# Starting the operand buffers of the dense products at multiples of 1024 bytes

## The chip, the cores and the metric

The kernel runs on one core of one Trainium2 chip. The metric is the device time of one execution in microseconds; the kernel before takes 3093.85 us (median of three runs). Engine names follow the profile: PE is TensorE's matmuls, PEld its weight loads, DVE VectorE, ACT ScalarE, POOL GpSimd, SP the engine that issues the DMAs.

## The reference

One layer of a hybrid decoder on 2048 tokens of width 1024, in float32:

```python
h = rms_norm(x, norm_mix)
proj = h @ w_in                                   # 1024 -> 2944 padded columns
o_a = gated linear attention(...)                 # small products only
o_b = gated recurrence(...)
o_c = dilated attention(...)
x = x + concat([o_a, o_b, o_c]) @ w_out           # 1024 -> 1024
h = rms_norm(x, norm_ffn)
up = causal_dwconv(h @ ffn_w_up, conv_w, conv_b)  # 1024 -> 2 * 2816, three taps
u_val, u_gate = split(up)
x = x + (gelu(u_gate) * u_val) @ ffn_w_down       # 2816 -> 1024
out = rms_norm(x, norm_final)
```

The four dense products (`w_in`, `w_out`, `ffn_w_up`, `ffn_w_down`) are nearly all of the arithmetic.

## The kernel before

The program runs six functions one behind the other: `input_projection` (tiles named `ip_`), `dilated_attention` (`at_`), `gated_linear_attention` (`gl_`), `recurrent_and_patterns` (`lr_`, `cb_`), `output_projection` (`op_`) and `conv_ffn` (`ff_`). Each has its own on-chip tiles and gives them back at its end. Everything is transposed: channels lie on the 128 partitions, tokens along the free dimension.

A dense product is made by the helper `product` (lines 35 to 46). Each operand is split into a high and a low part of type F32R (a 4-byte type), and for each slice of 128 input channels three matmuls add to one PSUM bank: high by high (line 43), high weights by low input (line 44), low weights by high input (line 45). In each, the weights are a 128x128 tile that is loaded first, and the moving operand is 512 tokens, 2048 bytes on every partition.

`conv_ffn` walks the 2048 tokens in two halves of 1024 and the 2816 channels in 22 pairs g (128 value channels with 128 gate channels). For each pair TensorE runs `up(g + 1)`, 4 banks of 8 slices and so 96 matmuls that read `h_hi` and `h_lo`, and then `down(g)`, 16 banks of one slice and so 48 matmuls that read `a_hi` and `a_lo`. DVE meanwhile takes the banks of `up` into `u` (`to_u`, line 2145), adds the banks of `down` to `x2` (`add_down`, line 2173), convolves `u` into `y` with ACT's help (`taps`, line 2062; `convolve`, line 2156) and splits the gated result into `a_hi` and `a_lo` (lines 2071 and 2166). At the end of each half the last pair's convolution has nothing beside it but the banks of the pair before it.

On-chip tiles are placed one behind the other in the order of their allocation, at steps of 32 bytes. The first free byte on each partition is 16512, that is 16 x 1024 + 128. `ffn_rstd` (8192 bytes) is allocated ahead of `output_projection` and outlives it. `conv_ffn` allocates `u` (2 rows of 2 + 1024 elements, 8208 bytes) ahead of `y`, `a_hi` and `a_lo`. All order between engines is by semaphores, written out by hand; SP issues all DMAs.

Of the kernel before, what the change touches and what calls it, by code (L numbers as in the profile page):

```python
# [7 lines left out]
F32 = mybir.dt.float32  # L8
F32R = mybir.dt.float32r
BF16 = mybir.dt.bfloat16  # L10
# [4 lines left out]
P = 128  # L15
# [1591 lines left out]
HALF = S // HALVES  # L1607
HB = HALF // NB
TAPS = 3
# [213 lines left out]
def conv_ffn(nc, x2_t, slabs, w_down, conv, gains, rstd, out_t):  # L1823
# [3 lines left out]
    with ExitStack() as ctx:  # L1827
# [3 lines left out]
        def sb(name, shape, dt=F32):  # L1831
            return ctx.enter_context(nc.sbuf_tensor("ff_" + name, shape, dt))
# [11 lines left out]
        dn_raw = sb("dn_raw", [P, D])  # L1844
        dn_hi = sb("dn_hi", [P, 2, D], F32R)
        dn_lo = sb("dn_lo", [P, 2, D], F32R)
        u = sb("u", [P, 2, TAPS - 1 + HALF])
        y = sb("y", [P, 2, HALF])
        a_hi = sb("a_hi", [P, 2, HALF], F32R)
        a_lo = sb("a_lo", [P, 2, HALF], F32R)  # L1850
# [4 lines left out]
        squares = sb("squares", [P, 2, NB])  # L1855
        gain = sb("gain", [P, 2, KT])
        ones = sb("ones", [P, P])
        eps = sb("eps", [P, 1])
        banks = [ctx.enter_context(nc.psum_tensor(f"ff_bank{i}", [P, NB], F32)) for i in range(8)]

# [446 lines left out]
def program(nc, t, out_t):  # L2307
    proj_t = nc.dram_tensor("proj_t", [TILES, P, S], F32, kind="Internal").ap()
    o_scratch = nc.dram_tensor("o_scratch", [len(DILATIONS), S, ROW], F32, kind="Internal").ap()
    mix_t = nc.dram_tensor("mix_t", [KT, P, S], F32, kind="Internal").ap()  # L2310
    input_projection(nc, t["x_t"], t["norm_mix"], t["w_in"], proj_t)
    dilated_attention(nc, proj_t, t["rope"], t["rotate"], t["masks"].bitcast(BF16), t["ident"], t["ident_bf"].bitcast(BF16), t["head_scales"], o_scratch)
    gated_linear_attention(nc, proj_t, t["gla_w_gate"], t["gla_b_gate"], t["starts"], t["causal"], t["ident"], t["gla_norm"], mix_t)
    recurrent_and_patterns(nc, proj_t, t["lru"], t["lru_w"], o_scratch, t["ident"], t["swa_norm"], mix_t)
    x2_t = nc.dram_tensor("x2_t", [P, KT, S], F32, kind="Internal").ap()
    with ExitStack() as ctx:

        rstd = ctx.enter_context(nc.sbuf_tensor("ffn_rstd", [P, S], F32))
        output_projection(nc, mix_t, t["x_t"], t["slabs"], rstd, x2_t)
        conv_ffn(nc, x2_t, t["slabs"], t["w_down"], t["conv"], t["gains"], rstd, out_t)  # L2320
# [57 lines left out]
```

## Time and profile before

| what | before |
|---|---|
| median of three runs | 3093.85 us (3091.38 to 3094.89) |
| span of the profiled execution | 3093.8 us |
| PE busy | 2735.2 us, 88% of the span, 12904 matmuls |
| DVE busy | 1802.4 us, 58% |
| ACT busy | 835.6 us, 27% |
| POOL busy | 671.2 us, 22% |
| mean granted TensorE clock | 0.918 of full speed |

The profiled execution took as long as the median of the runs, so durations of the trace can be summed against the median as they stand. A matmul's own duration in the trace (some 0.39 us) covers its whole way through the array, and consecutive matmuls overlap; what a matmul costs is read from the distance between two starts. A granted clock of 1.00 is TensorE at 2.4 GHz, 0.50 is 1.2 GHz.

### The profile page before, as it was taken

To read this page: it belongs to the slowest core of one execution; us is meant where nothing else is said; L and a number is where in the kernel's file an instruction comes from. 1 tells how busy PE (TensorE), PEld (TensorE's weight loads), DVE (VectorE), ACT (ScalarE), POOL (GpSimd) and SP (SyncE) were. 2 spreads that over 40 slices of the span, in tenths; PEclk is the share of its full clock that TensorE was granted. 3 is DMA by queue.
4 is the path that set the end of the run, shared out by engine and by line. 5 is a ranking of instruction groups with operands and counts; after the bars stand their busy time and mean duration, and the time that the engine had idled before them with its cause. 6 is when DMAs were issued, how large, how long until landed. Compare 5 with 4: busy or idle time off the path is not lost.

```text
span 3093.8 us, 35880 instructions
## 1 busy us (share of the span) xinstructions
PE 2735.2 (88%) x12904; PEld 2210.8 (71%) x12904; DVE 1802.4 (58%) x2200; ACT 835.6 (27%) x1159; POOL 671.2 (22%) x441
## 2 busy tenths in 40 slices
PE   7999999599985873179799999999979999999996
PEld 5888887299973551158578888888857888888884
DVE  7211111655564447933266776776776777776776
ACT  5000000166673425132122222222232222222212
POOL 3100000412320204512242122122131112122110
PEclk9999999799995556589899999999989999999998
DMA  4212121400013005254231111111124111111101
GB/s 150 85 68 75 71 75 54 179 27 29 29 37 123 27 2 172 85 207 157 101 152 48 41 54 47 41 58 44 41 96 150 41 41 61 41 41 61 41 28 55
DMA packets 90238, 226.64 MB, mean 73 GB/s; under 512 B 13680, under 2 KB 26752, under 8 KB 81728
## 3 DMA queue, kind: packets, MB, share of 16 engines
q1 hardware_dynamic: 90176, 225.85, 20.4%
q8 instruction: 34, 0.56, 0.1%
q14 instruction: 28, 0.23, 0.0%
HBM read 166.81 MB, written 59.02 MB: 73 GB/s over the span
## 4 chain that ended last, share of the span: by engine, by line
PE 47%; DVE 2%; POOL 1%; ACT 0%; issue 0%; DMA 0%; DVEq 0%; SPq 0%; ACTq 0%; POOLq 0%
PE ff_bank L43 16%; PE ff_bank L45 15%; PE ff_bank L44 15%; PE ff_bank L2281 1%; POOL ff_h_lo L1994 0%; DVE ff_h_lo L2136 0%; DVE ff_x L2181 0%; DVE ff_x L2173 0%; DVE ff_y L2156 0%; POOL ff_up_raw L1987 0%; DVE ff_out_rstd L2177 0%; DMA ff_gain<-in_gains 0%; ACT ff_up_hi L2042 0%; ACT ff_y L2062 0%; DVE ff_dn_lo L2130 0%
## 5 line engine op out<-in xcount | busy, mean ns | idle before, releaser
L43 PE MATMUL ff_bank<-ff_h_hi,ff_up_hi 128*128 128x512 f32 x1408 | 551.7, 392 | 26.3 <-POOL ff_h_lo L1994 26.3
L45 PE MATMUL ff_bank<-ff_h_hi,ff_up_lo 128*128 128x512 f32 x1408 | 550.1, 391 | 0.0
L44 PE MATMUL ff_bank<-ff_h_lo,ff_up_hi 128*128 128x512 f32 x1408 | 549.7, 390 | 0.0
L2173 DVE TENSOR_TENSOR ff_x<-ff_bank,ff_x 128x512 f32<-128x512 f32 x704 | 483.6, 691 | 23.7 <-PE ff_bank L45 17.7
L43 PEld LDWEIGHTS ff_bank<-ff_h_hi,ff_up_hi 128*128 128x128 f32 x1408 | 265.4, 189 | 83.0 <-issue 20.5
L43 PE MATMUL ff_bank<-ff_a_hi,ff_dn_hi 128*128 128x512 f32 x704 | 288.5, 410 | 27.4 <-DVE ff_x L2173 27.4
L2145 DVE TENSOR_TENSOR ff_u<-ff_bank,ffn_rstd 128x512 f32<-128x512 f32 x176 | 117.3, 687 | 334.0 <-PE ff_bank L45 333.9
L2003 POOL COPY ff_conv_now<-ff_conv_all 128x8 f32 (+1 forms) x44 | 130.6, 2967 | 830.5 <-DVE ff_y L2156 808.3
L43 PE MATMUL ip_bank<-ip_x_hi,ip_w_hi 128*128 128x512 f32 x736 | 290.9, 395 | 21.2 <-DVE ip_x_lo L255 17.3
L45 PEld LDWEIGHTS ff_bank<-ff_h_hi,ff_up_lo 128*128 128x128 f32 x1408 | 265.3, 188 | 56.4
L44 PEld LDWEIGHTS ff_bank<-ff_h_lo,ff_up_hi 128*128 128x128 f32 x1408 | 265.5, 189 | 56.1 <-issue 0.2
L44 PE MATMUL ip_bank<-ip_x_lo,ip_w_hi 128*128 128x512 f32 x736 | 288.7, 392 | 0.0
L45 PE MATMUL ip_bank<-ip_x_hi,ip_w_lo 128*128 128x512 f32 x736 | 288.6, 392 | 0.0
L44 PE MATMUL ff_bank<-ff_a_lo,ff_dn_hi 128*128 128x512 f32 x704 | 280.5, 398 | 0.0
L45 PE MATMUL ff_bank<-ff_a_hi,ff_dn_lo 128*128 128x512 f32 x704 | 280.5, 398 | 0.0
L266 DVE TENSOR_TENSOR ip_staged<-ip_bank,ip_rstd 128x512 f32<-128x512 f32 x92 | 63.2, 691 | 362.8 <-PE ip_bank L45 362.7
L2062 ACT ACTIVATE ff_y<-ff_u,ff_conv_now 128x1024 f32<-128x1024 f32 x88 | 104.6, 1237 | 526.4 <-DVE ff_u L2145 526.4
L2156 DVE SCALAR_TENSOR_TENSOR ff_y<-ff_u,ff_conv_now,ff_y 128x1024 f32<-128x1024 f32 x176 | 214.0, 1277 | 9.8 <-ACT ff_y L2062 9.8
L1987 POOL TENSOR_TENSOR ff_up_raw<-ff_up_raw,ff_gain 128x2048 f32<-128x2048 f32 x44 | 159.1, 3615 | 158.6 <-DMA ff_up_raw<-in_slabs 153.7
L43 PEld LDWEIGHTS ff_bank<-ff_a_hi,ff_dn_hi 128*128 128x128 f32 x704 | 133.7, 190 | 64.3 <-DVE ff_x L2173 29.5
L2067 ACT ACTIVATE ff_y<-ff_y 128x1024 f32<-128x1024 f32 x44 | 46.8, 1063 | 482.8 <-DVE ff_y L2156 482.8
L43 PEld LDWEIGHTS ip_bank<-ip_x_hi,ip_w_hi 128*128 128x128 f32 x736 | 139.6, 190 | 52.4 <-issue 11.6
(229 smaller groups left out, 4371.2 us busy)
## 6 DMA issues: line engine op xcount, KB each, us to landing
ff_up_raw<-in_slabs SPq DMA_DIRECT2D x44, 1024.0 KB, 4.8
proj_t<-ip_staged SPq DMA_DIRECT2D x92, 256.0 KB, 2.3
ff_dn_raw<-in_w_down SPq DMA_DIRECT2D x44, 512.0 KB, 3.2
ip_w_raw<-in_w_in SPq DMA_DIRECT2D x23, 512.0 KB, 3.3
o_scratch<-at_o_sb SPq DMA_DIRECT2D x48, 198.0 KB, 1.9
cb_rows<-o_scratch SPq DMA_DIRECT2D x24, 396.0 KB, 4.2
at_qkv<-proj_t SPq DMA_DIRECT2D x3, 3072.0 KB, 10.2
op_mix_in<-mix_t SPq DMA_DIRECT2D x32, 256.0 KB, 6.6
```

What stands on the lines that cost most here:

```text
L43: pe.matmul(out, w_hi[k], x_hi[k], start=(k == 0), stop=False)
L44: pe.matmul(out, w_hi[k], x_lo[k], start=False, stop=False)
L45: last = pe.matmul(out, w_lo[k], x_hi[k], start=False, stop=(k == n - 1))
L266: dve.tensor_tensor(staged[:, bank % 2, :], banks[bank][:, :], rstd[:, blk(b)], ALU.mult).then_inc(bank_free, 1)
L1987: pool.tensor_tensor(up_raw[:, :, :], up_raw[:, :, :], gain[:, 0, :].unsqueeze(2).to_broadcast([P, KT, 2 * P]), ALU.mult).then_inc(up_scal ...
L2003: pool.tensor_copy(conv_now[:, j, :, :], conv_all[:, bass.ds(e, 1), :, :].rearrange("p o a t -> p (o a) t")).then_inc(conv_w_ready, 1)
L2062: act.activation(y[:, a, :], u[:, a, TAPS - 1:], ACT.Identity, bias=conv_now[:, j, a, TAPS:TAPS + 1], scale=conv_now[:, j, a, TAPS - 1:TAP ...
L2067: act.activation(y[:, 1, :], y[:, 1, :], ACT.Gelu_apprx_tanh).then_inc(gelu_ready, 1)
L2145: dve.tensor_tensor(u[:, a, TAPS - 1 + b * NB:TAPS - 1 + (b + 1) * NB], banks[q][:, :], rstd[:, in_half(half, b)], ALU.mult).then_inc(move ...
L2156: dve.scalar_tensor_tensor(out=y[:, a, :], in0=u[:, a, tap:tap + HALF], scalar=conv_now[:, j, a, tap:tap + 1], in1=y[:, a, :], op0=ALU.mul ...
L2173: dve.tensor_tensor(at, banks[4 + m % 4][:, :], at, ALU.add).then_inc(dn_added, 1)
L2281: pe.matmul(banks[2 + m // KT][:, :], ones[:, :], squares[:, m % 2, :], start=(k == 0), stop=(k == KT - 1)).then_inc(square_used, 1)
```

## The change

Two edits. `u` is allocated near the end of `conv_ffn`'s tiles instead of ahead of `y`, `a_hi` and `a_lo`; and a tile `pad_to_1k` of 224 floats (896 bytes per partition), which nothing reads or writes, is allocated ahead of all six functions, so that the first tile of each of them begins at byte 17408, that is 17 x 1024.

```diff
@@ conv_ffn
         dn_hi = sb("dn_hi", [P, 2, D], F32R)
         dn_lo = sb("dn_lo", [P, 2, D], F32R)
-        u = sb("u", [P, 2, TAPS - 1 + HALF])
         y = sb("y", [P, 2, HALF])
         a_hi = sb("a_hi", [P, 2, HALF], F32R)
         a_lo = sb("a_lo", [P, 2, HALF], F32R)
...
         gain = sb("gain", [P, 2, KT])
         ones = sb("ones", [P, P])
+        u = sb("u", [P, 2, TAPS - 1 + HALF])
         eps = sb("eps", [P, 1])
@@ program
-    input_projection(nc, x_t, ...)
-    dilated_attention(nc, proj_t, ...)
-    gated_linear_attention(nc, proj_t, ...)
-    recurrent_and_patterns(nc, proj_t, ...)
     x2_t = nc.dram_tensor("x2_t", [P, KT, S], F32, kind="Internal").ap()
     with ExitStack() as ctx:
-
+        ctx.enter_context(nc.sbuf_tensor("pad_to_1k", [P, 224], F32))
+        input_projection(nc, x_t, ...)
+        dilated_attention(nc, proj_t, ...)
+        gated_linear_attention(nc, proj_t, ...)
+        recurrent_and_patterns(nc, proj_t, ...)
         rstd = ctx.enter_context(nc.sbuf_tensor("ffn_rstd", [P, S], F32))
         output_projection(nc, mix_t, t["x_t"], t["slabs"], rstd, x2_t)
         conv_ffn(nc, x2_t, t["slabs"], t["w_down"], t["conv"], t["gains"], rstd, out_t)
```

The instructions of every engine, their order, their sizes, their waits and the DMAs stay as they were; only addresses differ. The starts of the tiles that the dense products read, by the allocator's rule above (a slice within one of the moving tiles lies a multiple of 2048 bytes behind the tile's start, so it has the same remainder as the tile):

| tile | read as | start before | over a multiple of 2048 | start after | over a multiple of 2048 |
|---|---|---|---|---|---|
| `ip_x_hi`, `ip_x_lo` | moving | 63616, 129152 | 128 | 64512, 130048 | 1024 |
| `op_mix_hi`, `op_mix_lo` | moving | 114816, 147584 | 128 | 115712, 148480 | 1024 |
| `ff_h_hi`, `ff_h_lo` | moving | 24704, 57472 | 128 | 25600, 58368 | 1024 |
| `ff_a_hi`, `ff_a_lo` | moving | 200864, 209056 | 160 | 193536, 201728 | 1024 |
| `ip_w_hi`, `op_w_hi`, `ff_up_hi`, `ff_dn_hi` and their low parts | weights | all 128 over a multiple of 1024 | | all at a multiple of 1024 | |

Of the tiles that other matmuls read as moving operand and that the text speaks of, `ip_total` begins 128 over a multiple of 1024 before, `at_k_s` and `at_q_s` 416.

## Rows read from the trace of the kernel before

**Rows 1.** Page, part 1: busy us, share of the span, instructions, by engine.

```profile
PE 2735.2 (88%) x12904; PEld 2210.8 (71%) x12904; DVE 1802.4 (58%) x2200; ACT 835.6 (27%) x1159; POOL 671.2 (22%) x441
```

**Rows 2.** Windows by stage: stretch, its us, busy by engine, PEclk, DMA share, GB/s.

```profile
0.00:543.00 543.00, 514.68 (x2224) 421.36 (x2224) 145.76 (x171) 64.50 (x93) 66.24 (x43) 0.98 0.23 83
...
1338.00:1527.00 189.00, 182.33 (x776) 147.57 (x776) 59.63 (x71) 45.51 (x69) 39.86 (x32) 0.98 0.39 136
1527.00:2327.00 800.00, 751.76 (x3206) 607.59 (x3207) 573.75 (x647) 194.69 (x187) 197.03 (x110) 0.97 0.19 67
2327.00:3094.00 767.00, 740.79 (x3196) 600.21 (x3194) 549.62 (x640) 169.22 (x150) 134.38 (x61) 0.99 0.15 54
```

**Rows 3.** Waits of PE, whole span: who for whom, us in total, times, longest.

```profile
PE ff_bank L43 <- DVE ff_x L2173: 27.4, 3, 15.6
PE ff_bank L43 <- POOL ff_h_lo L1994: 26.3, 2, 19.5
...
PE op_bank L43 <- DVE op_mix_lo L1768: 19.2, 3, 16.5
PE ip_bank L43 <- DVE ip_x_lo L255: 17.3, 2, 11.0
```

**Rows 4.** Windows of PE alone, stretches without a gap: us, busy (matmuls), PEclk, DMA.

```profile
82.25:536.09 453.84, 453.84 (x2004) 1.00 0.19 70
1352.19:1404.82 52.63, 52.63 (x233) 1.00 0.53 180
1406.14:1449.25 43.11, 43.11 (x192) 1.00 0.40 136
1450.57:1493.67 43.10, 43.10 (x191) 1.00 0.26 89
1495.00:1521.78 26.78, 26.78 (x119) 1.00 0.00 1
...
1570.65:2263.14 692.49, 692.49 (x3024) 1.00 0.14 51
2325.91:3031.82 705.91, 705.91 (x3084) 1.00 0.15 54
```

**Rows 5.** Timeline of PE, one turn of the feed-forward loop: start us, duration, instruction.

```profile
1600.57 0.40 PE L43 MATMUL ff_bank<-ff_a_hi,ff_dn_hi 128*128 128x512 f32 x1
...
1611.78 0.40 PE L43 MATMUL ff_bank<-ff_h_hi,ff_up_hi 128*128 128x512 f32 x1
...
1633.57 0.40 PE L43 MATMUL ff_bank<-ff_a_hi,ff_dn_hi 128*128 128x512 f32 x1
```

**Rows 6.** Timeline of PE, first block of the input projection.

```profile
15.19 0.39 PE L43 MATMUL ip_bank<-ip_x_hi,ip_w_hi 128*128 128x512 f32 x1
...
17.68 0.39 PE L45 MATMUL ip_bank<-ip_x_hi,ip_w_lo 128*128 128x512 f32 x1
```

**Rows 7.** Timeline of PE behind the wait at the first half's end, clock 0.50.

```profile
2270.03 0.63 PE L44 MATMUL ff_bank<-ff_a_lo,ff_dn_hi 128*128 128x512 f32 x1
...
2273.02 0.63 PE L45 MATMUL ff_bank<-ff_a_hi,ff_dn_lo 128*128 128x512 f32 x1
```

**Rows 8.** Timeline of PE, plain float32 passes at full clock, in two places.

```profile
43.61 1.88 PE L314 MATMUL ip_bank<-ip_total,ip_ones 128*128 128x512 f32 x4
...
721.52 1.03 PE L665 MATMUL at_s<-at_k_s,at_q_s 128*128 128x256 f32 x4
```

**Rows 9.** Groups by line and shape: busy us, mean ns of one, idle before.

```profile
L665 PE MATMUL at_s<-at_k_s,at_q_s 128*128 128x256 f32 x384 | 100.2, 384 | 0.0
...
L314 PE MATMUL ip_bank<-ip_total,ip_ones 128*128 128x512 f32 x16 | 7.6, 597 | 0.6 <-ACT ip_rstd L218 0.6
```

**Rows 10.** Timeline of DVE, the next turn of the loop, and a backlog at 2276.

```profile
1634.47 11.19 DVE L2173 TENSOR_TENSOR ff_x<-ff_bank,ff_x 128x512 f32<-128x512 f32 x16
...
1656.05 1.22 DVE L2130 TENSOR_TENSOR ff_dn_lo<-ff_dn_raw,ff_dn_hi 128x1024 fp32r<-128x1024 f32 x1
...
2276.16 4.87 DVE L2173 TENSOR_TENSOR ff_x<-ff_bank,ff_x 128x512 f32<-128x512 f32 x8
```

More of the change, by code:

```diff
@@ L2310, in program @@
     mix_t = nc.dram_tensor("mix_t", [KT, P, S], F32, kind="Internal").ap()
[L2311 to L2314, printed above, removed]
     x2_t = nc.dram_tensor("x2_t", [P, KT, S], F32, kind="Internal").ap()
     with ExitStack() as ctx:
+        ctx.enter_context(nc.sbuf_tensor("pad_to_1k", [P, 224], F32))
+        input_projection(nc, t["x_t"], t["norm_mix"], t["w_in"], proj_t)
+        dilated_attention(nc, proj_t, t["rope"], t["rotate"], t["masks"].bitcast(BF16), t["ident"], t["ident_bf"].bitcast(BF16), t["head_scales"], o_scratch)
+        gated_linear_attention(nc, proj_t, t["gla_w_gate"], t["gla_b_gate"], t["starts"], t["causal"], t["ident"], t["gla_norm"], mix_t)
+        recurrent_and_patterns(nc, proj_t, t["lru"], t["lru_w"], o_scratch, t["ident"], t["swa_norm"], mix_t)
         rstd = ctx.enter_context(nc.sbuf_tensor("ffn_rstd", [P, S], F32))
```

## The prediction

> **What bounds the kernel now.** The first part of the page says that TensorE is busy for 88% of the span and DVE for 58% [rows 1]; that is an average, so next come the windows by stage. In the input projection, the output projection and both halves of the feed-forward part, together 2299 of 3094 us, PE is busy for 94 to 97% of the time and DVE for 27 to 72% [rows 2]. In these stages the waits of PE are few and sit at the stages' and halves' ends: 27.4, 26.3, 19.2 and 17.3 us in two or three waits each [rows 3]. Between them PE runs without a gap: one stretch of 453.84 us in the input projection, four of 165.62 us together in the output projection, and one in each half of the feed-forward part, 692.49 and 705.91 us, 2017.9 us in all at the full granted clock [rows 4]. What shortens a matmul there shortens the kernel; what shortens anything else does not.
>
> How long is a step, from one start to the next? In the input projection 453.84 us over 2003 steps is 226.6 ns, in the output projection 165.62 us over 731 steps is 226.6 ns [rows 4]. In the loop of the feed-forward part the 48 matmuls of a `down` take 11.21 us, 233.5 ns each, and the 96 of the next `up` 21.79 us, 227.0 ns each [rows 5]. At 2.4 GHz 512 columns take 213.3 ns. So 13.3 ns are lost in each `up` step and 20 ns in each `down` step.
>
> Is that loss one of addresses? Three readings say yes at least in part. First, `down` and `up` are the same instruction with the same sizes; what differs is that `a_hi` and `a_lo` begin 160 bytes over a multiple of 2048 and all other moving operands 128. Second, the extra wait that stands ahead of every three matmuls in `down` is not it: in the first block of the input projection there is one ahead of every three as well, and 11 steps take 2.49 us, 226.4 ns [rows 6]. Third, at the halved clock the loss is gone, with the same `a_hi` and `a_lo`: 7 steps take 2.99 us, 427 ns, which is 512 columns at 1.2 GHz [rows 7]. Nor do the plain float32 passes lose anything like it: three steps of 512 columns in 1.88 - 0.597 us, 428 ns, from a start at 128, and three of 256 columns in 1.03 - 0.384 us, 215 ns, from a start at 416, the last pass's own duration taken off; both stream a column per 1.2 GHz cycle even at the full clock, and are within 2 ns of that [rows 8, 9]. The loss thus shows only where the moving operand is read at 4 bytes per cycle of 2.4 GHz, which points at the reading of that operand, not at the array or the issue.
>
> The size is telling. 13.3 ns are 32 columns or 128 bytes, 20 ns are 48 columns or 192 bytes. Counted in pieces of 64 bytes (6.67 ns each) a step takes 34 pieces from a start at 128 and 35 from a start at 160, where its data fill 32. If reading sets out from a boundary at or below the start and passes over what lies ahead, 128 bytes are 2 pieces and 160 bytes are 2.5, so 3: both numbers come out of the offset with nothing fitted but the piece. That is my theory. The trace has no third offset to test it, so it is a guess, if a good one.
>
> **The change part by part.** No instruction, wait or DMA moves; only starts do. *The pad* takes the moving operands of `ip_`, `op_` and `up` from 128 to a multiple of 1024, *`u` last* takes those of `down` from 160 there too. The new step has no row. From below it is bounded by the columns alone, 213.3 ns; from above by no change, 227 (and 233.5). The nearest rows are the passes at 215 and 428 ns, 1 to 2 ns over their 213.3 and 426.7 [rows 8, 9]; I take 2.2 ns, their upper end with the rounding, and so 215.5 ns. Then:
> - input projection: 453.84 - 2003 x 0.2155 = 22.2 us;
> - output projection: 165.62 - 731 x 0.2155 = 8.1 us;
> - feed-forward: 692.49 - 3023 x 0.2155 = 41.0 us and 705.91 - 3083 x 0.2155 = 41.5 us;
> - the short runs outside these stretches, mostly waiting for data: 2 us by my estimate.
>
> The sum is 114.8 us; 3093.8 - 114.8 = 2979 us. With 213.3 ns it is 8840 x 2.2 ns more, 19 us, and 2960 us.
>
> A rule of the Trainium skill speaks to the same size: "TensorE: Matmul & The Clock Gate", section "Wait — 56ns, not 53.3ns?", has consecutive matmuls start N / 2.4 GHz plus about 2.5 ns apart once warm, 215.7 ns for 512 columns, whatever the address. By it the steps would be there already; the trace disagrees, with 226.6 and 233.5 ns [rows 4, 5].
>
> Does another engine take the gain? In `down` a bank is due every 3 x 215.5 = 647 ns. DVE's adds come 16 in 11.19 us now, at TensorE's pace; with a backlog it does 8 in 4.87 us, 609 ns each [rows 10]. It keeps up, with 38 ns to spare. A turn takes 33.00 us now [rows 5] and would take 31.0; DVE's last work for the next `down` ends at 1657.27 [rows 10], 23.7 us after that turn's `down` began at 1633.57 [rows 5], 7 us before it would be due. The weights arrive with DMA at 0.14 to 0.19 of its share [rows 4]. Nothing there becomes the bound; the waits at the halves' ends stay, since they hang on ACT and DVE.
>
> **The rivals.**
>
> *Only the odd 32 bytes count.* A start at 160 cuts through a piece at each end, so 33 pieces and not 32; the other 2 are a fixed price of each matmul in this mode. For it: 35 - 34 is all that the trace shows of an address. Against it: a fixed price that is exactly 128 bytes' time, next to an offset of 128 bytes, is a coincidence. Then `down` alone gains: the two long stretches hold 20 whole `down`s and 12 matmuls of the next each, 1944 steps, x 6.5 ns = 13 us: 3081 us.
>
> *Crossings of 1024 count.* From 128 or 160, 2048 bytes cross two multiples of 1024, from a multiple of it one. At one piece a crossing that gives 34 and 35 too, and 33 pieces after, 220 ns: 6.6 ns over the 2734 steps of the two projections, 7.0 over the 4162 of `up`, 13.5 over the 1944 of `down`, together 73 us: 3020 us. Against it: in pieces of 64 bytes a cut costs one more piece only if the piece itself is cut, and multiples of 1024 cut none.
>
> *The change does nothing.* The loss has another cause that goes with `down`: its weights, or its pattern of banks. Against it stands the plain step from 227 to 233.5 as soon as `a_hi` is read [rows 5]; for it, that the trace has no loop in which one kind of product reads from two offsets. 3094 us.
>
> A page puts its weight here: the Trainium skill, "Advanced Engine Details and Errata", section "SBUF Cachelines", speaks of lines of 16 bytes and full performance where accesses stay in a line. Both 128 and 160 are multiples of 16, so by it there would be nothing to gain; the difference of 6.5 ns between the two starts [rows 5] is not in that rule.
>
> *It becomes slower.* The boundary from which reading sets out is 2048 and not 1024 or less. All moving operands then begin 1024 over it, 16 pieces, and a step takes 48 pieces, 320 ns: 93 ns more over 6896 steps and 87 ns over 1944, 811 us: 3905 us. This turns on one thing, the size of the boundary, of which the trace says only that it is above 160; a boundary of 256, 512 or 1024 gives the forecast.
>
> **How the numbers follow.** Half for the forecast (2979 us; its own range is 2960 to 2990), 0.26 for the odd 32 bytes (3081), 0.11 for the crossings (3020), 0.08 for nothing (3094), 0.03 for the larger boundary (3905), the rest unnamed. The prediction is the likeliest's time. The range has to take in 3081 to hold eight in ten, and ends below at the price of bare columns, drawn in a little: 2964 to 3084 us holds some 0.86. A difference below 0.2%, 6 us, is about what a measurement of this kernel can't tell from no change. Forecast, crossings and odd bytes are all faster by more; with a little taken off for what I have not thought of, 0.86 faster, 0.09 the same, 0.05 slower.
>
> **What would show it.** In the profile after, one turn of the feed-forward loop should be 31.0 us in place of 33.00, with `up` and `down` steps alike at 215 to 216 ns; the gapless stretch of the input projection about 432 us in place of 453.84. With `up` still at 227 and `down` at 227 it is the odd 32 bytes; with both at 220 the crossings; with 227 and 233.5 nothing happened; with 320 the larger boundary. The steps at the halved clock should stay at 427 ns and PE's waits at the halves' ends within a few us in any case. The forecast would be wrong though the steps are right if DVE's adds, with 38 ns to spare per bank, made PE wait in `down`.

## The result and the profile after

The changed kernel takes 3079.64 us (median of four runs, 3074.57 to 3082.56) beside 3094.37 us for the kernel before: ratio 0.995, 95% interval 0.9937 to 0.9963, some 15 us. That is faster, clear of noise, but an eighth of the 115 us that were forecast. It is the time that the rival of the odd 32 bytes gave (3081 us); that its mechanism is not the right one either comes out further down.

The busy times by engine, part 1 of the page of the changed kernel, have hardly moved against [rows 1]:

```profile
PE 2714.8 (88%) x12904; PEld 2207.8 (72%) x12904; DVE 1794.9 (58%) x2200; ACT 835.4 (27%) x1159; POOL 671.5 (22%) x441
```

The windows of PE alone over the gapless stretches of the changed kernel (us, busy with the number of matmuls, granted clock, DMA) answer to [rows 4]:

```profile
77.13:533.63 456.50, 456.50 (x2015) 1.00 0.20 72
1402.95:1446.06 43.11, 43.11 (x192) 1.00 0.40 134
1447.38:1490.48 43.10, 43.10 (x191) 1.00 0.25 87
1566.96:2252.67 685.71, 685.71 (x3026) 1.00 0.15 52
2315.51:3014.14 698.63, 698.63 (x3084) 1.00 0.15 54
```

In the input projection a step is 456.50 / 2014 = 226.7 ns, as before, and the output projection's blocks take 43.11 and 43.10 us, to the last digit what they took. The whole gain is in the feed-forward part: 685.71 for 692.49 us (with two steps more) and 698.63 for 705.91 us, together 14.1 us, or 14.5 us for equal numbers of steps. One turn of its loop, in the timeline of PE in the changed kernel, beside [rows 5]:

```profile
1597.38 0.39 PE L43 MATMUL ff_bank<-ff_a_hi,ff_dn_hi 128*128 128x512 f32 x1
...
1608.26 0.39 PE L43 MATMUL ff_bank<-ff_h_hi,ff_up_hi 128*128 128x512 f32 x1
...
1630.02 0.39 PE L43 MATMUL ff_bank<-ff_a_hi,ff_dn_hi 128*128 128x512 f32 x1
```

The 48 steps of `down` are 10.88 us, 226.7 ns each in place of 233.5; the 96 of `up` are 21.76 us, 226.7 in place of 227.0. A turn is 32.64 us, not 31.0. What PE waits for at the stages' and halves' ends is what it was in [rows 3], within 2 us:

```profile
PE ff_bank L43 <- DVE ff_x L2173: 27.7, 3, 15.7
PE ff_bank L43 <- POOL ff_h_lo L1994: 26.6, 2, 19.5
PE ip_bank L43 <- DVE ip_x_lo L255: 17.6, 2, 11.9
PE op_bank L43 <- DVE op_mix_lo L1768: 17.3, 2, 16.5
```

### The profile page after: what moved, and what is told of

Read it like the earlier page. It is cut to its first block, busy times and chain, and to the rows that moved or that the text cites. A ratio compares the mean times of both kernels' runs of the same rounds, so it can differ in the third digit from the quotient of the medians.

```text
span 3076.1 us, 35880 instructions
## 1 busy us (share of the span) xinstructions
PE 2714.8 (88%) x12904; PEld 2207.8 (72%) x12904; DVE 1794.9 (58%) x2200; ACT 835.4 (27%) x1159; POOL 671.5 (22%) x441
## 4 chain that ended last, share of the span: by engine, by line
PE 47%; DVE 2%; POOL 1%; ACT 0%; issue 0%; DMA 0%; DVEq 0%; SPq 0%; ACTq 0%; POOLq 0%
PE ff_bank L43 15%; PE ff_bank L44 15%; PE ff_bank L45 15%; PE ff_bank L2281 1%; POOL ff_h_lo L1994 0%; DVE ff_h_lo L2136 0%; DVE ff_x L2181 0%; DVE ff_x L2173 0%; DVE ff_y L2156 0%; POOL ff_up_raw L1987 0%; DVE ff_out_rstd L2177 0%; DMA ff_gain<-in_gains 0%; ACT ff_up_hi L2042 0%; ACT ff_y L2062 0%; DVE ff_dn_lo L2130 0%
## 5 line engine op out<-in xcount | busy, mean ns | idle before, releaser
L2173 DVE TENSOR_TENSOR ff_x<-ff_bank,ff_x 128x512 f32<-128x512 f32 x704 | 477.0, 691 | 17.9 <-PE ff_bank L45 17.7
L43 PE MATMUL ff_bank<-ff_a_hi,ff_dn_hi 128*128 128x512 f32 x704 | 284.2, 404 | 27.7 <-DVE ff_x L2173 27.7
```

The source lines that it names most:

```text
L43: pe.matmul(out, w_hi[k], x_hi[k], start=(k == 0), stop=False)
L2173: dve.tensor_tensor(at, banks[4 + m % 4][:, :], at, ALU.add).then_inc(dn_added, 1)
```

## The experiments

Four theories on what a step in `down` loses were at stake in the course of the runs; "start" is the address at which an operand begins. A: a step pays for each piece of 64 bytes that its moving operand touches, plus two. B: the start has to be a multiple of something larger. C: what was slow in `down` was where `u` lay against `y` and `a`. D, formed after the first four runs: what counts is where the moving operand begins against the start of its own weights.

**The two edits apart.** `u_last` is the move of `u` without the pad, `pad_only` the pad without the move.

```diff
 u_last, conv_ffn:
-        u = sb("u", [P, 2, TAPS - 1 + HALF])     # ahead of y
+        u = sb("u", [P, 2, TAPS - 1 + HALF])     # behind ones
 pad_only, program:
+        ctx.enter_context(nc.sbuf_tensor("pad_to_1k", [P, 224], F32))
```

> Only the move of u, no pad: the moving operands of the down products begin 128 bytes over a multiple of 1024 in place of 160, all others stay at 128. Theory A (a step costs one piece of 64 bytes for each piece that the 2048 bytes touch, and two pieces more whatever the start): down steps 226.7 ns, all others 226.7 ns as before, time as with the whole change, 3080 us. Theory B (the start has to be a multiple of something larger, 256 to 1024, or else a step pays one piece more): down steps stay at 233.4 ns and the time at 3094 us.

> Only the pad: the moving operands of the two projections and of the up products begin at a multiple of 1024, those of the down products 32 bytes over one. Theory A: down steps stay at 233.4 ns, all others at 226.7, time as before, 3094 us. Theory B: the same for the down steps, so 3094 us; it differs from A only beside the run without the pad. Theory C (what was slow in down was where u lay against y and a, not the 32 bytes): also 3094 us, but then not in the run with everything 32 bytes off.

`u_last` takes 3081.36 us beside 3095.83, ratio 0.9955 (0.9943 to 0.9967); `pad_only` 3095.45 beside 3095.83, ratio 1.0 (0.9992 to 1.0009). So the move of `u` is the whole gain and the pad is worth nothing. The windows of PE over the second half's stretch, first of `u_last`:

```profile
2317.90:3016.53 698.63, 698.63 (x3084) 1.00 0.15 54
```

and of `pad_only`:

```profile
2326.01:3031.91 705.90, 705.90 (x3084) 1.00 0.15 54
```

698.63 us is the changed kernel's own figure, 705.90 that of the kernel before. B falls: the moving operands of `u_last` begin at 128 over a multiple of 1024 and cost no more than those at a multiple of it.

**Everything 32 bytes off.**

```diff
-        ctx.enter_context(nc.sbuf_tensor("pad_to_1k", [P, 224], F32))
+        ctx.enter_context(nc.sbuf_tensor("pad_to_1k", [P, 232], F32))
```

> The whole change with a pad of 928 in place of 896 bytes: every operand of the dense products, moving or weights, begins 32 bytes over a multiple of 1024. Theory A: all steps of the dense products at 233.3 ns, 6.7 ns more on some 9000 steps at full clock, 60 us above the changed kernel, 3140 us. Theory C (only the place of u against y and a counts): as the changed kernel, 3080 us.

3081.67 us beside 3095.83, ratio 0.9957 (0.9944 to 0.997), and not 3140. The windows of PE in this kernel, input projection and second half:

```profile
80.18:535.14 454.96, 454.96 (x2008) 1.00 0.20 71
2318.51:3017.11 698.60, 698.60 (x3084) 1.00 0.15 54
```

454.96 / 2007 is 226.7 ns from moving operands that begin 32 bytes over a multiple of 1024. A falls with it: those 32 bytes cost nothing by themselves. C would still do.

**The start by itself.** This program leaves the layer out (its expectation says what it does) and lets TensorE run 24 equal matmuls from each of eleven starts (from 0 once more at the end). It was executed once, as the other small programs were:

```python
for name, start in STARTS:
    at = start // 4
    for _ in range(REPEAT):
        pe.matmul(bank(), w[:, 0:P], moving[name][:, at:at + NB], start=True, stop=True)
```

> Not the reference's computation: the input is copied to the output, and beside it TensorE runs groups of 24 equal matmuls of the F32R type back to back, each group from another start of its moving operand over a multiple of 2048, then with weights 32 bytes off, with fewer columns, and in other types; no result of them is used. Theory A: 226.7 ns from 0, 64, 128, 512 and 1024; 233.3 ns from 4, 16, 32, 48, 96 and 160; weights 32 bytes off change nothing; 384 columns 173.3 ns and 256 columns 120.0 ns from a multiple of 64, 126.7 ns for 256 columns from 32 (the two extra pieces are a fixed price); bfloat16 512 columns 215 ns from either start, plain float32 passes 428 ns from either. Theory B: 233.3 ns from 64 and 128 too. If the two extra pieces are a share and not a fixed price, 256 columns take 113.3 ns.

Its timeline of PE, one row for each group; the distance from a row's start to the next row's, over the count, is the mean step:

```profile
56.39 5.60 PE L2371 MATMUL mb_bank<-mb_from_zero,mb_w_even 128*128 128x512 f32 x24
61.83 5.84 PE L2371 MATMUL mb_bank<-mb_from_four,mb_w_even 128*128 128x512 f32 x24
67.51 5.72 PE L2371 MATMUL mb_bank<-mb_from_sixteen,mb_w_even 128*128 128x512 f32 x24
...
84.25 5.67 PE L2371 MATMUL mb_bank<-mb_from_sixtyfour,mb_w_even 128*128 128x512 f32 x24
89.75 5.77 PE L2371 MATMUL mb_bank<-mb_from_ninetysix,mb_w_even 128*128 128x512 f32 x24
95.37 5.76 PE L2371 MATMUL mb_bank<-mb_from_onetwentyeight,mb_w_even 128*128 128x512 f32 x24
100.97 5.78 PE L2371 MATMUL mb_bank<-mb_from_onesixty,mb_w_even 128*128 128x512 f32 x24
106.58 5.61 PE L2371 MATMUL mb_bank<-mb_from_fivetwelve,mb_w_even 128*128 128x512 f32 x24
112.03 5.60 PE L2371 MATMUL mb_bank<-mb_from_kib,mb_w_even 128*128 128x512 f32 x24
...
122.92 5.76 PE L2373 MATMUL mb_bank<-mb_from_zero,mb_w_odd 128*128 128x512 f32 x24
128.51 4.35 PE L2375 MATMUL mb_bank<-mb_from_kib,mb_w_even 128*128 128x384 f32 x24
132.70 3.03 PE L2377 MATMUL mb_bank<-mb_from_zero,mb_w_even 128*128 128x256 f32 x24
135.57 2.99 PE L2379 MATMUL mb_bank<-mb_from_thirtytwo,mb_w_even 128*128 128x256 f32 x24
138.40 5.35 PE L2381 MATMUL mb_bank<-mb_half,mb_w_half 128*128 128x512 bf16 x24
143.59 5.34 PE L2383 MATMUL mb_bank<-mb_half,mb_w_half 128*128 128x512 bf16 x24
```

From 0: (61.83 - 56.39) / 24 = 227 ns, and 227 from 512 and 1024. From 4 it is 237, from 64 229, from 96 234. And from 128, the start that costs nothing in the kernel before, it is 233: A's 226.7 is wrong there. Here the weights begin at a multiple of 2048; in the kernel before both began 128 over one. With the weights 32 bytes off and the moving operand at 0 it is 233 too. That gave theory D. 384 and 256 columns take 175 and 120 ns, 15 and 13 over their 160 and 106.7 (the last steps with 384 columns are 173.4 ns, 13.4 over), so the 13.3 ns is a price of each matmul, not a share. 256 columns from 32 took 118 ns, where A said 126.7; that is less than from 0, so with 256 columns the difference of the starts shows no price, which D as it stands doesn't explain. bfloat16, with half the bytes, takes 216 ns from either start, plain float32 429 ns from either.

**Weights against moving operand.** This is the same kind of program, now with the moving operand fixed and the weights' start swept in steps of 32 bytes, and then some pairs. Theory E, in its expectation, is A's successor: each of the two starts has its own price.

> Not the reference's computation: the input is copied to the output, and beside it TensorE runs groups of 24 equal F32R matmuls back to back; no result of them is used. 16 groups read the same moving operand, from a multiple of 2048, with weights that begin 0, 32, 64 up to 480 bytes over one; then come moving operand and weights both 32 over, both 128 over, 160 and 128 over, 0 and 256 over, and weights of 64 and of 32 columns. Theory D (a step depends on where the moving operand begins against its own weights, through a clash of the two reads): both 32 and both 128 over give 226.7 ns, as 0 and 0; 160 against 128 gives 233; and somewhere in the sweep steps may fall below 226.7, at the least to 215.5. With 64 and 32 columns of weights fewer bytes are loaded, so that the 13.3 ns over the bare columns shrink to 6.7 and 3.3. Theory E (a weights' start and a moving start are each priced for themselves, by pieces of 64 bytes): the sweep alternates between 226.7 and 233.3 by odd multiples of 32, both 32 over costs 233.3 or 240, and columns of weights do not matter.

Rows of its timeline of PE (the word behind `mb_w_` counts the steps of 32 bytes; the four groups of `both` have moving operand and weights 32 and 32, 128 and 128, 160 and 128, 0 and 256 over a multiple of 2048; `narrow` has 64 columns of weights, `strip` 32):

```profile
53.23 5.61 PE L2364 MATMUL mb_bank<-mb_moving,mb_w_zero 128*128 128x512 f32 x24
58.68 5.75 PE L2364 MATMUL mb_bank<-mb_moving,mb_w_one 128*128 128x512 f32 x24
...
86.68 5.67 PE L2364 MATMUL mb_bank<-mb_moving,mb_w_six 128*128 128x512 f32 x24
92.19 5.76 PE L2364 MATMUL mb_bank<-mb_moving,mb_w_seven 128*128 128x512 f32 x24
97.78 5.61 PE L2364 MATMUL mb_bank<-mb_moving,mb_w_eight 128*128 128x512 f32 x24
103.23 5.75 PE L2364 MATMUL mb_bank<-mb_moving,mb_w_nine 128*128 128x512 f32 x24
...
142.34 5.63 PE L2366 MATMUL mb_bank<-mb_both,mb_w_both 128*128 128x512 f32 x24
147.81 5.65 PE L2368 MATMUL mb_bank<-mb_both,mb_w_both 128*128 128x512 f32 x24
153.30 5.76 PE L2370 MATMUL mb_bank<-mb_both,mb_w_both 128*128 128x512 f32 x24
158.90 5.63 PE L2372 MATMUL mb_bank<-mb_both,mb_w_both 128*128 128x512 f32 x24
164.37 5.68 PE L2374 MATMUL mb_bank<-mb_moving,mb_w_narrow 128*64 128x512 f32 x24
169.89 5.72 PE L2376 MATMUL mb_bank<-mb_moving,mb_w_strip 128*32 128x512 f32 x24
```

The first of the four groups of `both` again, in a window that begins at 144.6 us, behind its first steps:

```profile
144.41 3.56 PE L2366 MATMUL mb_bank<-mb_both,mb_w_both 128*128 128x512 f32 x15
```

227 ns at a difference of 0, 233 from 32 to 160, 230 at 192, 233 at 224, and at 256 again 227, from where the sweep repeats. Both starts 32 over: 5.47 us for 24, 228 ns, with an uneven beginning; its last 14 steps are (3.56 - 0.39) / 14, some 226.5 ns each. Both 128 over: 229, and 0 against 256: 228, both likewise, with last steps of 226.6 ns; 160 against 128: 5.60 us, 233 ns to the last. E falls, D holds for 512 columns, with a period of 256 bytes: the difference of the two starts modulo 256 is what counts. No difference gives less than 226.7 ns, and fewer columns of weights do not help either (230 and, from the last row, 5.72 less one matmul's 0.39 over 23 steps, 232).

**D in the kernel.** `weights_too` gives the down weights the same 160 as the moving operands of `down`, which stay where they were; `weights_only` moves the weights alone to 160 while the moving operands are at 128; `up_apart` takes the changed kernel and moves the up weights alone by 128.

```diff
 weights_too (u still ahead of y), weights_only (u moved last):
+        sb("pad_dn", [P, 8])
         dn_hi = sb("dn_hi", [P, 2, D], F32R)
         dn_lo = sb("dn_lo", [P, 2, D], F32R)
...
+        sb("pad_a", [P, 248])
         y = sb("y", [P, 2, HALF])
 up_apart, on the changed kernel:
+        sb("pad_up", [P, 32])
         up_hi = sb("up_hi", [P, 2, KT, 2 * P], F32R)
         up_lo = sb("up_lo", [P, 2, KT, 2 * P], F32R)
+        sb("pad_dn", [P, 224])
         dn_raw = sb("dn_raw", [P, D])
```

> The kernel before, with a pad of 32 bytes ahead of the down weights and one behind u, so that both the down weights and the moving operands of down begin 160 bytes over a multiple of 1024; nothing else moves in its remainder. Theory D (the difference of the two starts counts): down steps fall to 226.7 ns and the time to 3081 us as with u moved last. Theory A (the moving operand's own 32 bytes count): down steps stay at 233.4 ns and the time at 3095 us.

> The kernel with u moved last and no pad in front, with 32 bytes ahead of the down weights and a pad behind them, so that the down weights begin at 160 over a multiple of 1024 and the moving operands of down at 128. Theory D: down steps go back to 233 ns and the time to 3094 us, although every moving operand begins at a multiple of 128. Theory A: down steps 226.7 ns, 3081 us.

> The changed kernel with the up weights alone moved, so that they begin 128 bytes over a multiple of 1024 and their moving operands at one; all else keeps its remainder. Theory D (the difference of a matmul's two starts, taken modulo 256): the up steps rise from 226.7 to 233.4 ns, 4224 x 6.7 = 28 us, to 3108 us, although all moving operands begin at multiples of 1024. Theory A (the moving operand's start alone): no change, 3080 us.

`weights_too` takes 3081.98 us beside 3095.06, ratio 0.9963 (0.995 to 0.9976); `weights_only` 3093.71, ratio 1.0001 (0.9992 to 1.001); `up_apart` 3105.54 beside 3095.48, ratio 1.003 (1.0018 to 1.0042). All three go D's way, and A and C have nothing left: in `weights_too` `u` still lies ahead of `y` and the gain is there, in `weights_only` it is moved last and the gain is gone. The windows of PE over the second half's stretch, of `weights_too`:

```profile
2317.01:3016.99 699.98, 699.98 (x3084) 1.00 0.15 54
```

of `weights_only`:

```profile
2323.33:3028.56 705.23, 705.23 (x3083) 1.00 0.15 54
```

and one turn of the loop in the timeline of PE of `up_apart`:

```profile
1600.50 0.39 PE L43 MATMUL ff_bank<-ff_a_hi,ff_dn_hi 128*128 128x512 f32 x1
...
1611.39 0.40 PE L43 MATMUL ff_bank<-ff_h_hi,ff_up_hi 128*128 128x512 f32 x1
...
1633.71 0.40 PE L43 MATMUL ff_bank<-ff_a_hi,ff_dn_hi 128*128 128x512 f32 x1
```

`up` takes 22.32 us, 232.5 ns a step, with every moving operand at a multiple of 1024; `down` stays at 10.89 us. Some 5.8 ns on 4224 steps are 24 us, a little less than the 28 expected; the measured time is 25.9 us above the changed kernel's 3079.64.

**The 13.3 ns that stay.** A third program of the small kind is to show whether they hang on what is read. Of its two theories G says that they come from reading new moving data, H that each matmul pays them whatever it reads.

> Not the reference's computation: the input is copied to the output, and beside it TensorE runs groups of 32 equal F32R matmuls back to back; no result of them is used. All starts are multiples of 2048, but for the last group. The question is the 13.3 ns that stay when the difference of the starts is right. Theory G (they come from the reading of new moving data): a moving operand that repeats one element, or one line of 64 bytes, takes 215.5 ns a step, and the weights 32 bytes off cost nothing with it; 512 real columns 226.7. Theory H (a price per matmul whatever is read): 226.7 ns for the repeated element and line too. Both: 384 columns 173.3 and 256 columns 120.0 ns once settled; always the same bank 226.7. With 64 of the 128 partitions G leaves open whether less is read at once, H says 226.7.

Rows of its timeline of PE (`one` repeats a single element, `line` 64 bytes, `odd` is `one` with the weights 32 bytes off):

```profile
47.47 7.42 PE L2363 MATMUL mb_bank<-mb_moving,mb_w_full 128*128 128x512 f32 x32
54.72 5.73 PE L2363 MATMUL mb_bank<-mb_moving,mb_w_fewer 128*128 128x384 f32 x32
60.29 3.99 PE L2363 MATMUL mb_bank<-mb_moving,mb_w_half 128*128 128x256 f32 x32
64.12 7.16 PE L2363 MATMUL mb_bank<-mb_moving,mb_w_one 128*128 128x512 f32 x32
71.12 7.91 PE L2363 MATMUL mb_bank<-mb_moving,mb_w_line 128*128 128x512 f32 x32
78.86 7.50 PE L2363 MATMUL mb_bank<-mb_moving,mb_w_same 128*128 128x512 f32 x32
86.29 7.57 PE L2363 MATMUL mb_bank<-mb_moving,mb_w_rows 64*128 64x512 f32 x32
93.79 7.27 PE L2363 MATMUL mb_bank<-mb_moving,mb_w_odd 128*128 128x512 f32 x32
```

`same` and `odd` again, in windows that begin at 81.6 and 94.3 us, behind their uneven first steps:

```profile
81.21 5.15 PE L2363 MATMUL mb_bank<-mb_moving,mb_w_same 128*128 128x512 f32 x22
...
94.11 6.95 PE L2363 MATMUL mb_bank<-mb_moving,mb_w_odd 128*128 128x512 f32 x31
```

`full` takes 227 ns, `fewer` (384 columns) 174 and `half` (256) 120, as before. `one` takes 219: 8 of the 13.3 ns go when one element is repeated, so H falls; but 219 is not G's 215.5, and `line`, which reads no new data either, takes 242, more than new data does, so G falls as it stands. Where the 13.3 ns come from stays open. `same` settles at (5.15 - 0.39) / 21 = 226.7 ns, and `rows` ends with steps of 226.6 in the trace: neither the bank nor the number of partitions takes the price away. In `odd` the first step alone is uneven (0.32 us, from 93.79 to 94.11); the others take (6.95 - 0.38) / 30 = 219 ns, as in `one`, at a difference of starts that costs 233 with real data. When the moving operand repeats one element, the price of the difference is gone. That speaks for a clash of the two reads, moving operand and weights, but doesn't show it; the inside of it is not seen in any trace.

## Why the prediction was wrong, step by step

**What bounds the kernel** was right: the gain on the stretches without a gap, 14.1 us, is nearly all of the kernel's 14.7 us, and the waits at the halves' ends, 27.7 us for 27.4, did not move.

**The loss as one of addresses, in size.** Here it failed: the new step, put at 215.5 ns in the terms of the sum, measures 226.7. That 13.3 ns are 128 bytes' time and 20 ns, rounded up, 160 bytes' was taken as the offset showing through; it was a coincidence. From 128, from 32 and from a multiple of 1024 a step is 226.7 ns alike, as long as the weights have the same remainder. The 13.3 ns are a price that every F32R matmul on real data paid in these runs at full clock, with 256 and 384 columns as with 512. The plain float32 passes, 1 to 2 ns over their columns, were no measure of an F32R step. With that the terms for the two projections (30.3 us) and the share of `up` in the feed-forward term fall away, and of 114.8 us there stay the 6.7 ns of each `down` step, 13 us over the 1944 in whole `down`s, and some 1.5 us in all of uneven first steps of `up` (the last section has them).

**What differs between `down` and `up`.** The prediction had it that only the moving start differs. The starts' table says more: in `up` and the projections moving operand and weights are both 128 over a multiple of 1024, and in `down` they are 160 and 128 over one. That was there to be read, in the rows of the moving operands and of the weights together.

**The rival of the odd 32 bytes** gave the time, 3081 us, with the wrong reason: 32 odd bytes on both operands cost nothing (3081.67 us), 32 on the weights alone cost as much as 32 on the moving operand (3093.71 us). That the measured time lies inside the prediction's range, which was drawn wide enough to hold this rival, is luck as to the mechanism. **The crossings of 1024** fell with `up` at 226.7 ns, **the larger boundary** too: a start at 1024 over a multiple of 2048 is as good as one at 0. **That nothing changes** was wrong in the time, but it named `down`'s weights, and their start is half of the cause.

A rule of the Trainium skill bears on this: "SBUF — State Buffer", section "Who interferes with whom", gives TensorE two independent read ports, one for the moving operand and one for the weights, and says that it never waits on anyone. For bfloat16 no run here contradicts it (216 ns from either start). For F32R with 512 columns at full clock the measured steps go with the two starts taken together, by some 7 ns in steps of 32 bytes, which two reads that never affect each other would not give; there the measurement decides.

**DVE's adds** kept up, as far as they were put to it: a bank now comes every 680 ns and not 647. Whether they would at 647 was not tested.

## What to carry to other kernels

Where F32R operands (4 bytes) stream at one column per cycle of the full clock, 512 columns to a matmul, give a matmul's weights and its moving operand starts that are equal modulo 256 bytes; the absolute start doesn't matter (32, 128 and 1024 all gave 226.7 ns), so one tile of odd size between two operand buffers is what to look for, and one move mends it. A surplus that equals an offset in size is a reason to look for a second pair of offsets, not yet a mechanism; list the starts of both operands before one of them is blamed. A program of a few dozen equal matmuls for each case told in one run how the price goes with the two starts; the timed kernels then confirmed it at three of them.

## What the runs showed that was not expected

The price of the difference is not graded by it: of the differences measured with 512 columns, weights less moving start modulo 256, 0 costs nothing, 192 some 3 ns, 240 some 5, and 32 to 160 and 224 between 6 and 7; a moving start 4 bytes on costs 10, more than any. With 256 columns the one difference measured, 224, cost nothing.

Steps of F32R are sometimes uneven for a while where the product changes. In the kernel before, the first seven steps of the `up` at 1611.78 take 1.62 us, 231 ns each, and the later ones 226.7, which makes its mean of 227.0; in the changed kernel the first step of `up` is 226.7 ns already. Equal differences alone don't prevent it: in `weights_too` both starts of `down` are 160 over a multiple of 1024, both of `up` 128, and the first five to seven steps of each are uneven, so that a turn takes 32.71 us in place of 32.64 and the second half 699.98 us in place of 698.63. Nor does every change of starts bring it: in the sweep of `weight_steps` the steps at 256 are 227 ns from the first on, though those before them, at 224, were 233. What decides it isn't shown.

No start brought a step of 512 columns below 226.7 ns, and no version among the runs is faster than the changed kernel.
